# Third layer's input projection: two chunks of a gate as seven block products

## The chip, the cores and the metric

The kernel runs on one core of a Trainium2 chip. The metric is the device time of one execution in microseconds (us), the median of several runs. The engines of the core work side by side, each through its own list in order, and signal each other by semaphores: TensorE (PE; its weight loads are PEld), VectorE (DVE), ScalarE (ACT), GpSimd (POOL) and SyncE (SP), which issues most of the transfers from memory.

## The reference, cut to what matters

Three transformer layers on 256 rows of width 1024, all in float32. The third layer (`second_block`) begins with one wide projection, whose columns are then used for retention, for a block attention (MoBA) and for two sigmoid gates:

```python
h = rmsnorm(x, norm1_w[l])
proj = h @ w_in[l]
rq, rk, rv, rg, mq, mk, mv, ga, gb = jnp.split(proj, split_points, axis=-1)
...
mix = jax.nn.sigmoid(ga) * a + jax.nn.sigmoid(gb) * b
x = x + mix @ w_o[l]
```

`a` is the retention's output after `w_ret_out`, `b` the attention's after `w_moba_out`. The gate `ga` has 1024 columns, which are two chunks of 512.

## The kernel before

**Units.** Weights come in units of 128 x 2048 numbers (1 MB): for the projection a unit is half a chunk, 512 rows of W by 512 columns. SP loads units into a ring `raw` of three slots (`load`, L562), each by two transfers of 512 KB, as soon as the low half of the unit three places earlier in the ring has been made (`ring_slot_free`, L556). ScalarE makes the rounded high half (`split_high`, L774), after TensorE has used the unit three places earlier; VectorE makes the rest, the low half (`split_low`, L1271). A product of float32 precision is then three matmuls: x high by W high, x low by W high, x high by W low. For a tile of 128 rows, a block of four k and 512 columns that is 12 matmuls; a unit serves both row tiles, so it is 24.

**The stage.** `P2_COLS` (L190) orders the 13 chunks of the projection. TensorE's loop (L2475) goes over the 26 half chunks j = 0 to 25, chunk c = j // 2; each chunk fills two PSUM banks (`SETS[c % 2]`: banks 0 and 1, or 2 and 3), one for each row tile. Chunks 0 to 2 are the attention's q, k and v, 3 and 4 the retention's q and k, 5 and 6 its v, 7 and 8 its gate, 9 and 10 the gate `ga`, 11 and 12 the gate `gb`. Between the half chunks TensorE does the small work of attention and retention: logits and probabilities times V (`MOBA_L`, `MOBA_T`, `MOBA_PV`, L538: the last two pairs in the midst of j = 15), the transposes of the rotated q and k after j = 16 and 17 (they wait for `pv_low` 8 at L2499: the last lows of the attention's output, made by VectorE's `softmax_out`, L1387), the retention scores after j = 18 and the retention outputs after j = 20. ScalarE (L1208) and VectorE (L1783) have loops over the same j, with the high and low of the unit three ahead in each step, and the steps that belong to j ahead of or behind it. The order in these loops is written out by hand and is the order of execution on each engine.

**The seven-product form is already used** in the feed-forward stages (`ffn` on each engine): two steps of the hidden layer together are a 2 x 2 block product, rows 0 and 1 of x by two halves of the depth, two halves of the depth by two column blocks. Seven products of 12 matmuls on sums of the blocks take the place of eight. There the x sums (`x_sums`, L1458), the weight sums (T1, T2, T4 on VectorE; B12 + B22 by an adding transfer from GpSimd, `weight_sums`) and the sums of the products (U2, C12, C22) are steps of VectorE and ScalarE. Row tiles have different scales (1 / rms), which a sum over row tiles must respect: rows of tile 0 are first multiplied with the ratio of the scales, for which TensorE spreads a row of ratios over the partitions by one small matmul (`x_row_scales`).

**The arena** (L343 and on) is a part of on-chip memory that the stages use in turn: in this one it holds, in order, the softmax probabilities (`probs`, `probsT`), `m_sq`, `m_tok`, `gate_a` (whose place holds the attention's transposed q and k first), `m_v`, `gate_b`, `r_v`, `r_gate`, `r_a`.

Of the kernel before, what the change touches and what calls it, by code (L numbers as in the profile page):

```python
# [26 lines left out]
F32 = mybir.dt.float32  # L27
F32R = mybir.dt.float32r
ALU = mybir.AluOpType
# [116 lines left out]
def program(nc, x, norm_mix_g, norm_ffn_g, ev_w_in, ev_w_out, ev_q_norm_g, ev_k_norm_g, ev_pool_w,  # L146
# [43 lines left out]
    P2_COLS = (3072, 3584, 4096, 0, 512, 1024, 1536, 2048, 2560, 4608, 5120, 5632, 6144)  # L190
    U_P2 = [add_wide(W2, c) for c in P2_COLS]
    U_MOBA = add_tall(w_moba_out_2[0], range(2))
# [3 lines left out]
    N_UNITS = len(units)  # L196
    RING_UNITS = [n for n in range(N_UNITS) if not any(0 <= n - u < FFN_UNITS and FFN_ORDER[n - u][0] == "P" for u in U_FFN)]
    RING_AT = {n: m for m, n in enumerate(RING_UNITS)}
# [8 lines left out]
    with ExitStack() as ctx:  # L207
# [125 lines left out]

        take = Carve(SOFTMAX_END)
        m_sq = blocks(take(NT * 512), NT)
        m_tok = blocks(take(NT * 512), NT)
        gate_a = blocks(take(NT * D), NT)
        m_qT = gate_a[:, 0, :].rearrange("p (j t) -> p j t", j=4)
        m_kT = gate_a[:, 1, :].rearrange("p (j t) -> p j t", j=4)
        m_v = blocks(take(NT * 512), NT)  # L340
        gate_b = blocks(take(NT * D), NT)
        r_qT = gate_b[:, 0, :].rearrange("p (j t) -> p j t", j=4)
        r_kT = gate_b[:, 1, :].rearrange("p (j t) -> p j t", j=4)  # L343
        r_v = blocks(take(NT * D), NT)
        r_gate = blocks(take(NT * D), NT)

        r_tok = xn[:, :, :].rearrange("p t (b n) -> p b t n", b=2)
# [54 lines left out]
        mv_copied, rv_copied, rg_ready = sem("mv_copied"), sem("rv_copied"), sem("rg_ready")  # L402
        gates_ready = sem("gates_ready")
        rope_step, roped = sem("rope_step"), sem("roped")
        ropeT_ready, ropeT_copied = sem("ropeT_ready"), sem("ropeT_copied")
# [38 lines left out]
        def slot_tile(ring, n, k, cols):  # L444
# [10 lines left out]
                    (gates_ready, 6), (gates_ready, 8)]  # L455
        wide_chunks += [(u, c % 2, [P2_READS[c]]) for c, u in enumerate(U_P2)]

# [43 lines left out]
        def sums_made(f, p, i):  # L501

            return len(DVE_SUMS) * pair_seq(f, p) + DVE_SUMS.index(i) + 1

        def b12_block(p):
# [49 lines left out]
        def _(sp):  # L555
# [103 lines left out]
            for n in range(early):  # L659
                load(n)  # L660
                if n == U_POOL:
                    load_consts("causal", "keep", masks_in)
                if n == U_Q:
                    load_consts("bands", "bands", bands_in)
                if n == U_Q + 1:
                    load_consts("rope", "rope", rope_in)
            n = early
            while n < N_UNITS:
                if n in U_FFN:
                    load_ffn(U_FFN.index(n))  # L670
                    n += FFN_UNITS
                else:
                    load(n)
                    n += 1
# [9 lines left out]
        def _(pool):  # L684
# [65 lines left out]
            for e in (1, 2, 3, 4):  # L750
# [6 lines left out]
                if e in (1, 3):  # L757
                    weight_sums(e // 2)
            head_rstd((4, 5, 6, 7), 8)
            for t in range(NT):  # L760

# [11 lines left out]
        def _(act):  # L773
# [430 lines left out]
            x_high(4, 4)  # L1204
            split_high(U_P2[0] + 2)
            act.wait_ge(rstd_ready, 10)
            U = U_P2[0]
            for j in range(2 * len(U_P2)):  # L1208
                c, last = divmod(j, 2)
                if j in MOBA_T:  # L1210
                    pair_T(1, MOBA_T[j])
                for i in MOBA_PV.get(j, ()):
                    softmax_out(1, i)
                if last:
# [6 lines left out]
                    elif c in (5, 6):  # L1221
                        for t in range(NT):
                            copy_chunk(unit, t, r_v[:, t, (c - 5) * 512:(c - 4) * 512], rv_copied, 4)
                    elif c in (7, 8):
                        for t in range(NT):
                            copy_chunk(unit, t, r_gate[:, t, (c - 7) * 512:(c - 6) * 512], rg_ready, 4, ACT.Silu)
                    elif c >= 9:
                        g, half = divmod(c - 9, 2)
                        if half == 0 and g == 0:
                            act.wait_ge(logits_ready, 8)  # L1230
                        if half == 0 and g == 1:
                            act.wait_ge(rscore_ready, RET_HEADS)
                        for t in range(NT):
                            copy_chunk(unit, t, (gate_a, gate_b)[g][:, t, half * 512:(half + 1) * 512], gates_ready, 4, ACT.Sigmoid)
# [35 lines left out]
        def _(dve):  # L1270
# [509 lines left out]
            dve.wait_ge(rstd_ready, 10)  # L1780
            gn_steps = 0
            U = U_P2[0]
            for j in range(2 * len(U_P2)):  # L1783
                c, last = divmod(j, 2)
                if last and c < 2:
                    head_sums((4 + 2 * c, 5 + 2 * c), 8)
# [26 lines left out]
                if j in MOBA_SOFT:  # L1813
                    pair_norm(1, MOBA_SOFT[j])
                split_low(U + j + 3)
                if last and c < 2:
                    for t in range(NT):
                        if c == 1:
# [3 lines left out]
                                   head_rs[:, 4 + 2 * c + t, :].unsqueeze(2).to_broadcast([P, 8, HD]), 4).then_inc(head_normed, 1)  # L1822
                if j == 18:
                    dve.wait_ge(decay_in, 16)
                    for h in range(RET_HEADS):
                        dve.wait_ge(rscore_ready, h + 1)
                        nc.vector.tensor_tensor(r_a[:, h, :], bank(4 + h, 0, TRI), decay[:, h, :], ALU.mult).then_inc(decayed, 1)
                if j == 20:

                    for t in range(NT):  # L1830
                        for h in range(RET_HEADS):
                            dve.wait_ge(ro_ready, h + 1)
                            nc.vector.bn_stats(gn_stats[:, t, h, :], bank(4 + h, t * RET_DV, (t + 1) * RET_DV)).then_inc(gn_done, 1)
                        for h in range(RET_HEADS):
                            dve.wait_ge(gn_done, RET_HEADS * t + h + 1)
                            ins = nc.vector.bn_aggr(gn_mv[:, t, h, :], gn_stats[:, t, h, :])
                        ins.then_inc(gn_var_ready, 1)
                if j == 22:
# [53 lines left out]
        def _(pe):  # L1892
# [575 lines left out]
            def moba_logits(pairs):  # L2468
# [3 lines left out]
                for i in pairs:  # L2472
                    softmax_logits(M_LB[i % 2], m_qT[:, i, :], m_kT[:, i, :], True).then_inc(logits_ready, 1)

            for j in range(2 * len(U_P2)):  # L2475
                c, second = divmod(j, 2)
# [6 lines left out]

                wide(U_P2[c], second, xk=4 if j < 2 else None, mid=mid)
                if j in (3, 5):
                    f = (j - 3) // 2
                    for t in range(NT):
                        pe.wait_ge(head_normed, 4 + 2 * f + t + 1)
# [77 lines left out]
```

## Time and profile before

| what | value |
|---|---|
| three runs | 959.81 us median (959.67 to 960.73) |
| the profiled execution | 959.3 us, span 957.5 us |
| TensorE busy | 947.9 us, 99% of the span |
| VectorE, ScalarE, GpSimd busy | 769.1, 574.5, 73.7 us (80, 60, 8%) |
| the projection of the third layer | about 555.9 to 719.5 us of the span |
| granted TensorE clock, mean | 0.999 of full speed |

Times of rows are microseconds from the beginning of the span. A busy share is an average over the whole span; what a change in one stage is worth is read from that stage. TensorE's matmuls overlap in the records: one of 512 columns is shown with about 0.39 us, but the next begins 0.227 us after it. An idle mark in a row (in square brackets) says how long the engine stood before that row, and what ended it; a row without one began when the one before let it.

### The profile page before, as it was taken

What the parts mean: (1) busy time and instruction counts of PE and PEld (TensorE: products, weight loads), DVE (VectorE), ACT (ScalarE), POOL (GpSimd) and SP (SyncE); (2) the same over time, 40 slices, a digit from 0 to 9 for tenths busy, and PEclk for the clock granted to TensorE, in tenths of its full rate; (3) what the DMA queues carried; (4) which work ended last, traced back from release to release, by engine and by line L of the source; (5) the groups of instructions that cost most, each with busy time, mean ns of one, the idle gap of its engine ahead of it and who ended that gap; (6) DMA issues with size and microseconds to landing.
All of it is one profiled execution on the core that took longest, in us unless ns stands there. A gap on an engine that the chain in (4) does not pass through costs nothing.

```text
span 957.5 us, 11746 instructions
## 1 busy us (share of the span) xinstructions
PE 947.9 (99%) x4599; PEld 781.4 (82%) x4599; DVE 769.1 (80%) x793; ACT 574.5 (60%) x610; POOL 73.7 (8%) x85
## 2 busy tenths in 40 slices
PE   7999999999999999999999999999999999999998
PEld 6877888888888888888888888888888888888887
DVE  4978999989865777999989885963565779999995
ACT  7556676666655755676666655566344456665672
POOL 3511101101000000101101021000000001101010
PEclk9999999999999999999999999999999999999999
DMA  8645989785464436879786365446435485987751
GB/s 304 258 132 181 269 281 246 183 301 132 142 226 139 158 107 220 242 247 252 205 282 158 123 210 195 154 154 198 153 122 209 157 265 151 312 237 208 253 132 45
DMA packets 125159, 190.07 MB, mean 199 GB/s; under 512 B 7208, under 2 KB 87216, under 8 KB 125104
## 3 DMA queue, kind: packets, MB, share of 16 engines
q1 hardware_dynamic: 110992, 172.73, 53.6%
q0 software_dynamic: 13952, 16.52, 9.8%
q8 instruction: 37, 0.61, 0.2%
q14 instruction: 18, 0.15, 0.0%
q10 hardware_dynamic: 160, 0.07, 0.0%
HBM read 188.24 MB, written 1.05 MB: 198 GB/s over the span
## 4 chain that ended last, share of the span: by engine, by line
PE 94%; DVE 3%; ACT 1%; DMA 1%; issue 1%; POOL 0%; ACTq 0%; SPq 0%; DVEq 0%
PE psum L1903 27%; PE psum L1908 27%; PE psum L1904 27%; PE psum L2019 4%; PE psum L1896 2%; PE psum L1898 2%; PE psum L1897 2%; DVE arena L1683 1%; PE psum L2384 1%; DVE small L1682 1%; PE psum L2036 1%; DMA raw<-in_ev_w_in 1%; PE psum L2415 1%; ACT arena L855 1%; DVE low L1277 1%
## 5 line engine op out<-in xcount | busy, mean ns | idle before, releaser
L1277 DVE TENSOR_TENSOR low<-raw,high 128x2048 fp32r<-128x2048 f32 (+1 forms) x111 | 250.0, 2254 | 94.2 <-ACT high L783 94.1
L783 ACT ACTIVATE high<-raw 128x2048 fp32r<-128x2048 f32 (+1 forms) x113 | 213.6, 1890 | 91.0 <-PE psum L1908 83.9
L1903 PE MATMUL psum<-high,xh 128*128 128x512 f32 x664 | 264.2, 398 | 0.4 <-ACT high L798 0.3
L1904 PE MATMUL psum<-high,xl 128*128 128x512 f32 x664 | 259.0, 390 | 0.0
L788 ACT ACTIVATE high<-arena 128x2048 fp32r<-128x2048 f32 x84 | 161.0, 1917 | 69.1 <-PE psum L1908 64.8
L1283 DVE TENSOR_TENSOR low<-arena,high 128x2048 fp32r<-128x2048 f32 x84 | 191.6, 2287 | 6.0 <-ACT high L788 6.0
L1908 PE MATMUL psum<-low,xh 128*128 128x512 f32 x664 | 172.9, 390 | 0.0
L1903 PEld LDWEIGHTS psum<-high,xh 128*128 128x128 f32 x664 | 124.7, 188 | 27.9 <-issue 1.2
L1908 PEld LDWEIGHTS psum<-low,xh 128*128 128x128 f32 x664 | 124.3, 188 | 26.1 <-issue 0.3
L1904 PEld LDWEIGHTS psum<-high,xl 128*128 128x128 f32 x664 | 124.8, 188 | 24.5
L1903 PE MATMUL psum<-high,mh 128*128 128x512 f32 x248 | 99.2, 400 | 0.0
L1904 PE MATMUL psum<-high,ml 128*128 128x512 f32 x248 | 96.8, 391 | 0.0
L1903 PE MATMUL psum<-high,gh 128*128 128x512 f32 x240 | 93.7, 390 | 0.0
L1904 PE MATMUL psum<-high,gl 128*128 128x512 f32 x240 | 93.4, 389 | 0.0
L1908 PE MATMUL psum<-low,mh 128*128 128x512 f32 x248 | 65.2, 389 | 0.0
L1908 PE MATMUL psum<-low,gh 128*128 128x512 f32 x240 | 59.3, 389 | 0.0
L1903 PEld LDWEIGHTS psum<-high,mh 128*128 128x128 f32 x248 | 46.6, 188 | 10.5 <-ACT xn L938 0.8
L1908 PEld LDWEIGHTS psum<-low,mh 128*128 128x128 f32 x248 | 46.6, 188 | 9.9
L1904 PEld LDWEIGHTS psum<-high,ml 128*128 128x128 f32 x248 | 46.6, 188 | 9.1
L1908 PEld LDWEIGHTS psum<-low,gh 128*128 128x128 f32 x240 | 45.1, 188 | 9.3
L1903 PEld LDWEIGHTS psum<-high,gh 128*128 128x128 f32 x240 | 45.1, 188 | 9.3
L1904 PEld LDWEIGHTS psum<-high,gl 128*128 128x128 f32 x240 | 45.1, 188 | 9.3
(207 smaller groups left out, 1047.3 us busy)
## 6 DMA issues: line engine op xcount, KB each, us to landing
raw<-in_ffn_w SPq DMA_DIRECT2D x68, 512.0 KB, 6.3
arena<-in_ffn_w SPq DMA_DIRECT2D x64, 512.0 KB, 7.1
raw<-in_w_in SPq DMA_DIRECT2D x52, 512.0 KB, 4.6
raw<-in_od_w_qkv SPq DMA_DIRECT2D x24, 512.0 KB, 4.8
raw<-in_w_ffn_down SPq DMA_DIRECT2D x22, 512.0 KB, 6.2
arena<-in_ffn_w POOLq DMA_DIRECT2D x16, 512.0 KB, 7.5
arena<-in_w_ffn_gate SPq DMA_DIRECT2D x16, 512.0 KB, 6.4
arena<-in_w_ffn_up SPq DMA_DIRECT2D x16, 512.0 KB, 7.4
```

The source lines that it names most:

```text
L783: nc.scalar.activation(high[:, n % RING, 0:cols], raw[:, r, 0:cols], ACT.Copy).then_inc(high_ready, 1)
L788: nc.scalar.activation(high[:, n % RING, :], src, ACT.Copy).then_inc(high_ready, 1)
L855: nc.scalar.activation(p, p if a else bank(lb[b], c0, c1), ACT.Exp, scale=-1.0 if a else 1.0, bias=row_max[:, b, t:t + 1], accum_out=row_s ...
L1277: nc.vector.tensor_tensor(low[:, n % RING, 0:cols], raw[:, RING_AT[n] % RING, 0:cols], high[:, n % RING, 0:cols].bitcast(F32), ALU.subtrac ...
L1283: nc.vector.tensor_tensor(low[:, n % RING, :], src, high[:, n % RING, :].bitcast(F32), ALU.subtract).then_inc(low_ready, 1)
L1896: nc.tensor.matmul(out, sh, wh, start=start, stop=False, skip_group_check=True)
L1897: nc.tensor.matmul(out, sh, wl, start=False, stop=False, skip_group_check=True)
L1898: return nc.tensor.matmul(out, sl, wh, start=False, stop=stop, skip_group_check=True)
L1903: nc.tensor.matmul(out, sh, wh, start=start, stop=False, skip_group_check=True)
L1904: nc.tensor.matmul(out, sl, wh, start=False, stop=False, skip_group_check=True)
L1908: return nc.tensor.matmul(out, sh, slot_tile(low, n, k, cols)[:, c0:c1], start=False, stop=stop, skip_group_check=True)
L2019: ins = nc.tensor.transpose(bank(dst_bank, j * P, (j + 1) * P), src, ident)
```

## The change

The two chunks of `ga` (c = 9 and 10, j = 18 to 21) become one block product: A is x (rows of tile 0 and 1 by the two halves of the depth), B the four units (B11 and B21 of the first chunk, B12 and B22 of the second). Seven products, in the order 1, 5, 6, 2, 3, 7, 4, take the place of the four units of 24 matmuls; products 1, 2 and 3 use B11, B21 and B22 out of the ring, the others the sums T1 = B12 - B11, T2 = B22 + T1, T4 = B21 - T2 and B12 + B22 (the block of product 7), which lie in the arena. B12 is loaded by SP directly into the arena (`GA_X12`, over `probs`, `probsT` and part of `m_v`), and later GpSimd adds B22 to it by two adding transfers, so B22 is read twice. `m_v` moves up in the arena for that. The sums of x are made at the beginning of the stage (j = 1 to 4): four copies of the transposed x out of PSUM, the small matmul, five steps of VectorE, and their highs and lows into free halves of `mh`, `ml` and into `gh`, `gl`. Sums of products are added by VectorE; the sigmoids are written by ScalarE as the four blocks come. `p2_unit(j)` numbers the units behind the block product. In the diff below the parts follow in the order of the file: SP, GpSimd, ScalarE, VectorE, TensorE.

```diff
+    PAIR_ORDER = (1, 5, 6, 2, 3, 7, 4)
...
+        GA_X12, GA_XT2 = arena[:, 0:UNIT], arena[:, take.at:take.at + UNIT]
...
+            ga_block_read = {p2_unit(22): 1, p2_unit(23): 3, p2_unit(24): 2}
             while n < N_UNITS:
-                if n in U_FFN:
+                if n in ga_block_read:
+                    sp.wait_ge(ga_t_ready, ga_block_read[n])
+                if n == U_GA[7]:
+                    sp.wait_ge(pv_ready, 8)
+                    dst = GA_X12.rearrange("p (k c) -> p k c", k=4)
+                    for k0, cols, src in wide_src(W2, GA_COLS[1], 512, 0):
+                        sp.dma_start(dst[:, k0:k0 + 2, :], ...).then_inc(ga_b12_in, 16)
+                if not in_ring(n) and n in U_GA.values():
+                    n += 1
...
             head_rstd((4, 5, 6, 7), 8)
+            pool.wait_ge(ga_t_ready, 1)
+            for k0, cols, src in wide_src(W2, GA_COLS[1], 512, 4):
+                pool.dma_start(dst[:, k0:k0 + 2, :], ..., accum_op=ALU.add).then_inc(ga_t3_in, 16)
...
+                if j == 18:
+                    ga_done(1)
+                    act.wait_ge(low_ready, U_GA[5] + 1)
+                    nc.scalar.activation(ga_s1, bank(GA_C11), ACT.Copy, scale=x_ratio).then_inc(ga_s1_ready, 1)
+                    split_high(U_GA[2])
+                    continue
+                if j == 19:
+                    ga_done(5)
+                    nc.scalar.activation(ga_C22, bank(GA_C12), ACT.Copy, scale=r1).then_inc(ga_s5_ready, 1)
+                    split_high(U_GA[3])
+                    act.wait_ge(ga_t3_in, 32)
+                    block_high(U_GA[7], GA_X12)
+                    act.wait_ge(ga_u2_ready, 1)
+                    nc.scalar.activation(ga_C12, bank(GA_C2), ACT.Copy, scale=r1).then_inc(ga_u2_copied, 1)
+                    continue
+                if j == 20:
+                    act.wait_ge(ga_t_ready, 3)
+                    block_high(U_GA[4], GA_XT2)
+                    ga_done(2)
+                    ga_gate(0, 0, bank(GA_C11), r0)
+                    act.wait_ge(ga_c12_ready, 1)
+                    ga_gate(0, 1, ga_C12, 1.0)
+                    split_high(p2_unit(22))
+                    continue
...
-                split_high(U + j + 3)
+                if j == 16:
+                    act.wait_ge(ga_t_ready, 1)
+                    block_high(U_GA[5], GA_XT1)
+                elif j == 17:
+                    act.wait_ge(ga_t_ready, 2)
+                    block_high(U_GA[6], GA_XT2)
+                else:
+                    split_high(p2_unit(j) + 3)
...
+                if j == 18:
+                    b21 = ga_raw(2)
+                    dve.wait_ge(low_ready, U_GA[6] + 1)
+                    nc.vector.tensor_tensor(GA_XT2, b21, GA_XT2, ALU.subtract).then_inc(ga_t_ready, 1)
+                    split_low(U_GA[2])
+                    split_low(U_GA[3])
+                    dve.wait_ge(decay_in, 16)
...
+                if j == 19:
+                    ga_done(6)
+                    dve.wait_ge(ga_s1_ready, 1)
+                    nc.vector.tensor_tensor(bank(GA_C2), bank(GA_C2), ga_s1, ALU.add).then_inc(ga_u2_ready, 1)
+                    block_low(U_GA[7], GA_X12)
+                    continue
+                if j == 20:
+                    ga_done(3)
+                    dve.wait_ge(ga_u2_copied, 1)
+                    nc.vector.scalar_tensor_tensor(out=ga_C12, in0=bank(GA_C12), scalar=r1, in1=ga_C12, op0=ALU.mult, op1=ALU.add
+                                                   ).then_inc(ga_c12_ready, 1)
+                    block_low(U_GA[4], GA_XT2)
+                    split_low(p2_unit(22))
+                    continue
+                if j == 21:
+                    ga_done(7)
+                    dve.wait_ge(ga_s5_ready, 1)
+                    nc.vector.scalar_tensor_tensor(out=ga_C22, in0=bank(GA_C2), scalar=r1, in1=ga_C22, op0=ALU.mult, op1=ALU.add
+                                                   ).then_inc(ga_c22_ready, 1)
+                    split_low(p2_unit(23))
+                    retention_stats()
+                    split_low(p2_unit(24))
+                    continue
+                if j == 2:
+                    mx_sums()
+                if j == 4:
+                    mx_lows()
+                if j == 15:
+                    b11 = ga_raw(1)
+                    dve.wait_ge(ga_b12_in, 32)
+                    nc.vector.tensor_tensor(GA_XT1, GA_X12, b11, ALU.subtract).then_inc(ga_t_ready, 1)
+                if j == 16:
+                    b22 = ga_raw(3)
+                    dve.wait_ge(ga_t_ready, 1)
+                    nc.vector.tensor_tensor(GA_XT2, b22, GA_XT1, ALU.add).then_inc(ga_t_ready, 1)
                 if last and c < 2:
                     head_sums((4 + 2 * c, 5 + 2 * c), 8)
                 if j in MOBA_SOFT:
                     pair_max(1, MOBA_SOFT[j], M_LB[MOBA_SOFT[j] % 2])
                 for i in MOBA_PV.get(j, ()):
                     softmax_out(1, i)
...
+            def ga_products(step):
+                if step == 0:
+                    pe.wait_ge(rg_ready, 1)
+                    ga_product(1, GA_C11, *ga_x(0, 0), True, False)
+                    pe.wait_ge(rg_ready, 2)
+                    pe.wait_ge(mx_low, 2)
+                    ga_product(5, GA_C12, *ga_sum(1, 1), True, False)
+                elif step == 1:
+                    pe.wait_ge(rg_ready, 3)
+                    ga_product(6, GA_C2, *ga_sum(0, 0), True, False)
+                    pe.wait_ge(ga_s1_ready, 1)
+                    ga_product(2, GA_C11, *ga_x(0, 1), False, True)
+                elif step == 2:
+                    pe.wait_ge(ga_s5_ready, 1)
+                    ga_product(3, GA_C12, *ga_sum(0, 1), False, True)
+                    pe.wait_ge(ga_u2_copied, 1)
+                    ga_product(7, GA_C2, *ga_sum(1, 0), False, True)
+                else:
+                    pe.wait_ge(ga_c22_ready, 1)
+                    ga_product(4, GA_C2, *ga_x(1, 1), False, True)
...
+                if j == 1:
+                    pe.wait_ge(mx_diag, 1)
+                    pe.wait_ge(mx_copied, 4)
+                    nc.tensor.matmul(bank(5, 0, P), m_ones, m_diag, ...).then_inc(mx_rbc, 1)
```

## Rows read from the trace of the kernel before

**Rows 1.** The page's head: span and number of instructions.
```profile
span 957.5 us, 11746 instructions
```
**Rows 2.** Windows of time: start:end, length, busy us (instructions) of PE, PEld, DVE, ACT, POOL, clock, DMA.
```profile
555.00:655.00 100.00, 99.93 (x514) 82.01 (x514) 68.62 (x115) 57.29 (x83) 8.64 (x9) 1.00 0.53 175
```
**Rows 3.** TensorE's timeline, 650 to 692: start, us, engine, line, operation, count, [idle before].
```profile
650.05 1.53 PE L2060 MATMUL psum<-arena 128*64 128x128 f32 x24
...
655.32 0.39 PE L1903 MATMUL psum<-high,xh 128*128 128x512 f32 x1
...
660.76 1.04 PE L2019 MATMUL psum<-cst,xn 128*128 128x128 f32 x8
661.55 0.47 PE L1903 MATMUL psum<-high,xh 128*128 128x512 f32 x1
...
686.97 0.59 PE L2515 MATMUL psum<-arena 128*128 128x256 f32 x2
...
691.96 0.58 PE L1903 MATMUL psum<-high,xh 128*128 128x512 f32 x1
```
**Rows 4.** The chain that ended last, in a feed-forward stage: start, us, what.
```profile
468.76 0.91 PE psum L1908 x4
471.48 0.91 PE psum L1908 x4
```
**Rows 5.** TensorE's timeline around the small matmul of the first feed-forward stage.
```profile
101.67 0.38 PE L2114 MATMUL psum<-arena 128*128 128x128 f32 x2
...
102.12 0.40 PE L1904 MATMUL psum<-high,xl 128*128 128x512 f32 x1
```
**Rows 6.** VectorE's sums in the feed-forward stages, by line: duration ns min/median/max, first and last start.
```profile
L1442 DVE TENSOR_TENSOR arena<-arena x12: 2281/2286/2292, 106.8 to 908.8; 128x2048 f32<-128x2048 f32 x12
...
L1463 DVE TENSOR_TENSOR arena<-arena,psum x3: 1221/1221/1222, 102.1 to 791.0; 128x1024 f32<-128x1024 f32 x3
```
**Rows 7.** SP's timeline: single issues of transfers in two bursts.
```profile
653.02 0.37 SPq L568 DMA_DIRECT2D raw<-in_w_in  x1
653.43 0.47 SPq L568 DMA_DIRECT2D raw<-in_w_in  x1
...
483.93 0.33 SPq L586 DMA_DIRECT2D raw<-in_ffn_w  x1
...
485.25 0.43 SPq L586 DMA_DIRECT2D raw<-in_ffn_w  x1
```
**Rows 8.** VectorE's timeline, 650 to 659.
```profile
650.70 2.29 DVE L1277 TENSOR_TENSOR low<-raw,high 128x2048 fp32r<-128x2048 f32 x1 [3.66 <-ACT high L783]
652.91 0.75 DVE L1389 TENSOR_TENSOR ml<-psum,mh 128x256 fp32r<-128x256 f32 x2
658.04 2.29 DVE L1277 TENSOR_TENSOR low<-raw,high 128x2048 fp32r<-128x2048 f32 x1 [4.38 <-ACT high L783]
```
**Rows 9.** Issue to landing (last number, us) of the transfers issued 653.02, 653.43 and 485.25.
```profile
raw<-in_w_in SPq DMA_DIRECT2D x1, 512.0 KB, 3.9
raw<-in_w_in SPq DMA_DIRECT2D x1, 512.0 KB, 4.8
...
raw<-in_ffn_w SPq DMA_DIRECT2D x1, 512.0 KB, 6.1
```
**Rows 10.** ScalarE's timeline at the first gate: table load, sigmoids, high.
```profile
679.05 1.28 ACT L846 ACT_TABLE_LOAD   x1 [3.43 <-PE psum L1908]
...
682.31 1.91 ACT L783 ACTIVATE high<-raw 128x2048 fp32r<-128x2048 f32 x1
```
**Rows 11.** The page's transfers from GpSimd's queue: count, size, median us to landing.
```profile
arena<-in_ffn_w POOLq DMA_DIRECT2D x16, 512.0 KB, 7.5
```
**Rows 12.** Windows of time at the end of the span; the third number from the right is the clock.
```profile
954.30:956.40 2.10, 0.00 (x0) 0.00 (x0) 0.69 (x1) 0.00 (x0) 0.00 (x0) 1.00 0.59 224
956.40:957.40 1.00, 0.00 (x0) 0.00 (x0) 0.00 (x0) 0.00 (x0) 0.00 (x0) 0.51 0.15 53
```
**Rows 13.** TensorE's timeline at the beginning: the first sixteen transposes.
```profile
4.56 3.39 PE L2219 MATMUL psum<-cst,xs 128*128 128x128 f32 x16
```

More of the change, by code:

```diff
@@ L196, in program, with in_ring @@
     N_UNITS = len(units)
-    RING_UNITS = [n for n in range(N_UNITS) if not any(0 <= n - u < FFN_UNITS and FFN_ORDER[n - u][0] == "P" for u in U_FFN)]
+    def in_ring(n):
+        for u in U_FFN:
+            if 0 <= n - u < FFN_UNITS:
+                return FFN_ORDER[n - u][0] != "P"
+        return units[n] is not None
+    RING_UNITS = [n for n in range(N_UNITS) if in_ring(n)]
     RING_AT = {n: m for m, n in enumerate(RING_UNITS)}
@@ L455, in program @@
                     (gates_ready, 6), (gates_ready, 8)]
-        wide_chunks += [(u, c % 2, [P2_READS[c]]) for c, u in enumerate(U_P2)]
+        wide_chunks += [(u, c % 2, [P2_READS[c]]) for c, u in enumerate(U_P2) if not 0 <= c - P2_PAIR < 2]
+        GA_BANKS = GA_C11, GA_C12, GA_C2 = 2, 3, 0
         def reads_before(unit):
@@ L1783, in _ @@
             for j in range(2 * len(U_P2)):
                 c, last = divmod(j, 2)
+                if j == 18:
[5 more added lines that the diff above has]
+                    dve.wait_ge(decay_in, 16)
+                    for h in range(RET_HEADS):
+                        dve.wait_ge(rscore_ready, h + 1)
+                        nc.vector.tensor_tensor(r_a[:, h, :], bank(4 + h, 0, TRI), decay[:, h, :], ALU.mult).then_inc(decayed, 1)
+                    continue
@@ L1822, in _ @@
                                    head_rs[:, 4 + 2 * c + t, :].unsqueeze(2).to_broadcast([P, 8, HD]), 4).then_inc(head_normed, 1)
[L1823 to L1837, printed above, removed]
                 if j == 22:
@@ L2473, in moba_logits, with ga_product, ga_x, ga_sum @@
                     softmax_logits(M_LB[i % 2], m_qT[:, i, :], m_kT[:, i, :], True).then_inc(logits_ready, 1)
+            def ga_product(i, out, sh, sl, start, stop):
+                n = U_GA[i]
+                pe.wait_ge(high_ready, n + 1)
+                for k in range(4):
+                    with_high(bank(out), n, k, 512, sh[:, k, :], sl[:, k, :], 0, 512, start and k == 0)
+                pe.wait_ge(low_ready, n + 1)
+                for k in range(4):
+                    ins = with_low(bank(out), n, k, 512, sh[:, k, :], 0, 512, stop and k == 3)
+                ins.then_inc(unit_used, 1)
+            def ga_x(t, q):
+                s = (slice(None), slice(4 * q, 4 * q + 4), slice(t * P, (t + 1) * P))
+                return xh[s], xl[s]
+            def ga_sum(t, q):
+                c = slice(t * P, (t + 1) * P)
+                if q == 0:
+                    return mh[:, 4:8, c], ml[:, 4:8, c]
+                return gh[:].rearrange("p a b n -> p (a b) n")[:, :, c], gl[:].rearrange("p a b n -> p (a b) n")[:, :, c]
+            def ga_products(step):
[15 more added lines that the diff above has]
+                    ga_product(7, GA_C2, *ga_sum(1, 0), False, True)
+                else:
+                    pe.wait_ge(ga_c22_ready, 1)
+                    ga_product(4, GA_C2, *ga_x(1, 1), False, True)
+            GA_FREED = ((gates_ready, 1), (ga_c12_ready, 1)), ((gates_ready, 4), (rg_ready, 4))
             for j in range(2 * len(U_P2)):
```

126 lines of the change are left out of this document (114 added, 12 removed).

## The prediction

> **What bounds the kernel now.** I read the page's busy shares first, then the stretch of the third layer's projection, then TensorE's timeline in it. The profiled execution took 959.3 us, of which 957.5 are the span [rows 1]; the median of the three runs is 959.81, so what I sum against 959.3 is carried over to the median by adding 0.5. In the first 100 us of the stage TensorE is busy 99.93 of 100 us, VectorE 68.6, ScalarE 57.3 [rows 2]: one engine is full, the others have room. In the timeline of the part that changes, no TensorE row carries an idle mark [rows 3]; a half chunk of 24 matmuls takes 5.44 us (655.32 to 660.76), then come the transposes of the rotated queries (0.79), the next half, and so on. So here the time is the number of TensorE instructions times their pitch, as long as nothing that TensorE waits for comes later than it does now. Both halves of that sentence have to be checked.
>
> **What is removed.** Two chunks of a gate are four half chunks: 4 x 24 = 96 matmuls of 512 columns. Seven products of 12 are 84. The same seven-product form runs in the feed-forward stages; one product there ends 2.72 us after the one before (468.76 to 471.48) [rows 4], which is 12 x 0.2267, the same pitch as 5.44 / 24. So 12 x 0.2267 = **2.72 us** less on the path. The transposes, retention scores and retention outputs (686.97 to 691.96, 4.99 us) stay between the products [rows 3].
>
> **What is added on TensorE.** One small matmul after j = 1 spreads the ratio of the two row scales. Its twin in the feed-forward stage stands at 101.67, and the second 512-column matmul behind it starts at 102.12, 0.45 later where 0.23 is usual [rows 5]: **0.22 us**.
>
> **What is added on the other engines early in the stage.** VectorE gets five steps of sums of x (1.22 for the scaling [rows 6], four of about half that: some 4 us at j = 2), two lows of 1024 columns (some 2.5 us at j = 4) and about 1 us of small steps ahead of the loop; ScalarE gets four copies out of PSUM and two highs, some 4 us. That is below a quarter of VectorE's 31 free us in that stretch [rows 2], and the highs and lows are made two half chunks ahead, so a delay of 3 to 4 us at j = 2 to 4 uses up part of some 8 us and is gone by j = 5. I cost it at nothing; if the cover failed it would be at most those 4 us once.
>
> **What is added as a wait.** This decides. At j = 15 VectorE makes the first sum, B12 - B11, and for it waits for B12 (ga_b12_in). B12 goes into the part of the arena that holds the softmax probabilities, so SP may load it only after the last probs x V product (pv_ready 8), and in SP's order it stands behind the load of B22. In the kernel before, the load at that place of the ring goes out at 653.02 and 653.43 [rows 7], released by the low half that VectorE began at 650.70 [rows 8]. pv_ready 8 is reached at about 651.6 (650.05 + 1.53) [rows 3], so B12's two transfers follow at about 653.9 and 654.3. When do they land? Alone, a pair lands 3.9 and 4.8 us after its issues, at 656.92 and 658.23: 1.31 apart [rows 7, 9]. Two more of the same size behind them land at 658.23 + 2 x 1.31 = 660.85. A burst of four in a feed-forward stage bears it out: first issue 483.93, fourth landing 485.25 + 6.1 = 491.35, 7.42 after the first issue [rows 7, 9]; from 653.02 that is 660.44. I take 660.6, between 660.4 and 660.9.
>
> VectorE works in order. Behind the waiting sum stand the two lows of the attention output (652.91 in the kernel before, 0.75 us) and the low of unit B11. The first of these make pv_low 8, and TensorE waits for pv_low 8 ahead of the transposes of the rotated queries after j = 16. In the kernel before that is satisfied 7 us early (652.91 + 0.75 = 653.66 against 660.76) [rows 3, 8]. With the sum in front: 660.6 + 2.2 (a sum of this size takes 2.29 [rows 6], and the next instruction starts 2.21 after its start, 650.70 to 652.91 [rows 8]) + 0.75 + about 0.1 of signals = 663.65. TensorE stands from 660.76 to 663.65: **2.9 us**, between 2.7 and 3.2. (The 0.22 us of the small matmul shift both sides alike.)
>
> [...]
>
> **What is queued behind, and does it hold?** From there on I ran each engine's list forward in the trace's durations (high 1.9 [rows 10], low 2.2 in a row, TensorE 2.72 a product). Products 1 and 5 would start at 670.8 and 673.5, 6, 2, 3 and 7 at 678.8 to 687.0, the retention outputs at 689.7, product 4 at 694.7. Highs and lows keep ahead of every product by 2 us or more: T4 and the lows of B21 and B22 by 681.6, decay by 683.6, the sum U2 by 684.3. The thinnest place is product 4: it waits for C22, which VectorE makes behind the low of the next unit, whose high ScalarE makes behind a table load of 1.28 [rows 10] and two sigmoids; I get C22 at 694.4, 0.3 us early. Loads of the next units are released earlier than now. POOL's adding transfers (B22 into B12) go out at about 663 and are needed at 679: covered, even at twice the 7.5 us of such a transfer in the feed-forward stages [rows 11]. Past the stage nothing moves but by the shift. I cost all this at nothing.
>
> **Sum without more:** -2.72 + 0.22 + 2.9 = +0.4 us: 959.7 for a profiled run, **960.2** as a median. The gain is there and the wait eats it.
>
> **What the stop does to TensorE's clock.** In the stage TensorE does not stop, and its granted clock is 1.00 [rows 2]. The one fall that the trace shows: its last matmul ends at 954.3, the stretch to 956.4 is still 1.00, the next 0.51, that is 1.2 instead of 2.4 GHz [rows 12]. So there 2.1 us without work were enough, and this stop is 2.9. What a start at the lower level costs: the first sixteen transposes take 3.39 us [rows 13], where eight take 0.79 later [rows 3], sixteen 1.58: 1.8 us more. (The clock column still says 1.00 there.) Part of a slow stretch may lie in the stop itself and cost nothing, so 0.9 to 1.8; I take 1.3.
> The Trainium skill, TensorE: Matmul & The Clock Gate, section HAM oscillation, says the same as a rule: waits for transfers between groups of matmuls send the array back to its low clock, and the next group starts slowly. By it the time is the one with the fall, without it the one without; no row of this kernel shows a stop of this length amid matmuls.
>
> **The rivals.**
> - *The stop comes, and the clock falls* (my forecast): 960.2 + 1.3 = **961.5**, between 960.9 and 962.3.
> - *The stop comes, the clock holds*: 960.2, between 959.9 and 960.5. For it: the only fall seen came when all work had ended, and nothing shows that a stop amid dense matmuls is treated alike.
> - *No stop, faster*: if B12 landed by about 657.9, as a lone pair does, the sum would be done and the two lows written by 660.8, and TensorE would not wait: 959.81 - 2.72 + 0.22 = 957.3. Against it: the pair ahead alone occupies the transfers until 658.23 [rows 7, 9]. It decides at 657.9; a landing between gives the values between.
> - *A second stop, clearly slower*: C22 late for product 4. It needs only 0.3 us more on the chain high, table load, two sigmoids, high, low; a second table load on ScalarE (1.28) [rows 10] would do it, adding 1 to 1.3: 962.8 with the fall.
> - *It does not do what it says*: fewer matmuls but at a longer pitch. The same form keeps the pitch in the feed-forward stages [rows 4]; I give it nothing of its own.
>
> **How the numbers follow.** Chances: fall 0.43, no fall 0.30, no or little stop 0.15, second stop 0.12. About 0.2% (1.9 us) is what a measurement of this kernel can tell from no change: below 957.9 is faster, above 961.7 slower. Faster: nearly all of the third case, 0.13. Slower: two fifths of the first (0.17) and nearly all of the last: 0.29. Within: 0.58. The range leaves out most of the third case and half of the last: 958.3 to 962.8. The likeliest case's own range is 960.9 to 962.3.
>
> **What would show it.** In the profile of the changed kernel: 84 matmuls between j = 18 and j = 21 at a pitch of 0.227; an idle mark of 2.7 to 3.2 us on TensorE's transposes after j = 16, released by VectorE's lows of the attention output; VectorE idle from about 653 to 660.6, ended by a transfer into the arena; granted clock 1.00 or a stretch near 0.5 right behind the stop; C22 ahead of product 4. The prediction is wrong if B12 lands before 658, if TensorE's stop is elsewhere, or if the products wait for lows.

## The result and the profile after

| | before | after |
|---|---|---|
| runs, median | 959.85 us (18 executions, 959.39 to 962.4) | 962.04 us (18 executions, 960.20 to 962.91) |
| the profiled execution | 959.3, span 957.5 | 962.16, span 960.3 |
| TensorE busy | 947.9 us | 948.0 us |

The ratio is 1.0018 with a 95% interval of 1.0012 to 1.0025; the medians differ by 2.19 us (0.23%). The changed kernel is slower, by about as much as can be told from no change; the prediction had given "slower" a chance of 0.29 and "within" 0.58. The forecast was 961.5, with 958.3 to 962.8 as its range.

The executions of the changed kernel fall into two groups by the mean granted clock of their records. Five have 1.000: 960.20 to 961.35, median 960.58. Thirteen have 0.998: 961.37 to 962.91, median 962.17. So there is a part that every execution has (960.58 against 959.85, +0.7 us) and a part of 1.6 us that most have. The profiled one is of the second group.

First the projection's windows (start:end, length, busy us and instructions of PE, PEld, DVE, ACT, POOL, clock, DMA share, GB/s). The first answers [rows 2].

```profile
555.00:655.00 100.00, 99.92 (x515) 82.04 (x514) 74.72 (x125) 61.40 (x90) 9.78 (x9) 1.00 0.53 175
655.00:720.00 65.00, 61.85 (x280) 51.51 (x279) 48.30 (x51) 35.42 (x31) 6.84 (x6) 0.97 0.53 162
```

In the first 100 us TensorE is as full as before; VectorE took 6.1 us more and ScalarE 4.1, and that cost TensorE nothing. In the rest 3.15 us of TensorE's time are missing, and the clock is 0.97. TensorE's timeline (start, us, line, operation, idle before) has one idle mark there, in the place of the 660.76 row of [rows 3]:

```profile
659.60 1.97 PE L2100 MATMUL psum<-low,xh 128*128 128x512 f32 x8
664.72 1.42 PE L2211 MATMUL psum<-cst,xn 128*128 128x128 f32 x8 [3.15 <-DVE ml L1496]
665.79 0.78 PE L2095 MATMUL psum<-high,xh 128*128 128x512 f32 x1
666.37 0.63 PE L2096 MATMUL psum<-high,xl 128*128 128x512 f32 x1
666.79 0.63 PE L2095 MATMUL psum<-high,xh 128*128 128x512 f32 x1
667.22 0.63 PE L2096 MATMUL psum<-high,xl 128*128 128x512 f32 x1
...
668.86 0.39 PE L2096 MATMUL psum<-high,xl 128*128 128x512 f32 x1
669.08 1.09 PE L2100 MATMUL psum<-low,xh 128*128 128x512 f32 x4
```

The releaser is line 1496, VectorE's low of the attention's output (line 1389 in the kernel before). Behind the stop the next matmuls start 0.42 to 0.43 apart, and from 668.86 on 0.22 apart again: half the rate, then the full one. VectorE's timeline says why the low came late; it answers [rows 8].

```profile
651.35 2.29 DVE L1384 TENSOR_TENSOR low<-raw,high 128x2048 fp32r<-128x2048 f32 x1 [3.66 <-ACT high L837]
661.71 2.29 DVE L1982 TENSOR_TENSOR arena<-arena,raw 128x2048 f32<-128x2048 f32 x1 [8.06 <-DMA arena<-in_w_in]
663.92 0.75 DVE L1496 TENSOR_TENSOR ml<-psum,mh 128x256 fp32r<-128x256 f32 x2
```

VectorE ended a unit's low at 653.6. For the two lows that TensorE needs it had nothing to wait for, but the sum T1 (line 1982) stood ahead of them in its list. That waited 8.06 us for a transfer into the arena. SP's timeline (its issues) shows where that transfer stood in the queue: the first row is B22's two transfers, the second B12's.

```profile
653.67 0.88 SPq L608 DMA_DIRECT2D raw<-in_w_in  x2
654.60 0.98 SPq L716 DMA_DIRECT2D arena<-in_w_in  x2
```

And the transfers (last number: us from issue to landing) of B12, issued at 654.60 and 655.11:

```profile
arena<-in_w_in SPq DMA_DIRECT2D x1, 512.0 KB, 5.7
arena<-in_w_in SPq DMA_DIRECT2D x1, 512.0 KB, 6.5
```

655.11 + 6.5 = 661.61, and the sum began at 661.71. Last, the granted clock from the stop on, in windows with the columns as above:

```profile
664.00:665.30 1.30, 0.58 (x5) 0.58 (x6) 1.30 (x4) 1.27 (x1) 1.00 (x2) 1.00 0.00 0
665.30:668.70 3.40, 3.40 (x12) 2.82 (x11) 3.40 (x2) 1.62 (x3) 1.47 (x2) 0.51 0.76 106
668.70:672.00 3.30, 3.30 (x16) 2.73 (x15) 2.57 (x2) 0.69 (x1) 0.00 (x0) 0.99 1.08 200
```

It falls only when TensorE works again, stays at the lower of its two levels (1.2 GHz) for 3.4 us, and is back at 2.4 at 668.7.

The products themselves are as forecast. The last four matmuls of four successive products (TensorE's timeline) stand 2.72 us apart, as in [rows 4]:

```profile
683.53 1.07 PE L2100 MATMUL psum<-low,mh 128*128 128x512 f32 x4
686.25 1.07 PE L2100 MATMUL psum<-low,xh 128*128 128x512 f32 x4
688.97 1.07 PE L2100 MATMUL psum<-low,gh 128*128 128x512 f32 x4
691.69 1.07 PE L2100 MATMUL psum<-low,mh 128*128 128x512 f32 x4
```

### The profile page after: what moved, and what is told of

The parts are those of the page before. It is cut to its first block, busy times and chain, and to the rows that moved or that the text cites. A ratio compares the mean times of both kernels' runs of the same rounds, so it can differ in the third digit from the quotient of the medians.

```text
span 960.3 us, 11779 instructions
## 1 busy us (share of the span) xinstructions
PE 948.0 (99%) x4589; PEld 781.8 (81%) x4589; DVE 790.6 (82%) x813; ACT 585.3 (61%) x622; POOL 79.5 (8%) x87
## 4 chain that ended last, share of the span: by engine, by line
PE 93%; DVE 3%; ACT 1%; DMA 1%; issue 0%; POOL 0%; SPq 0%; ACTq 0%; DVEq 0%
PE psum L2095 27%; PE psum L2096 26%; PE psum L2100 26%; PE psum L2211 4%; PE psum L2088 2%; PE psum L2090 2%; PE psum L2089 2%; DVE arena L1790 1%; DVE low L1384 1%; DMA arena<-in_w_in 1%; PE psum L2576 1%; DVE small L1789 1%; PE psum L2228 1%; PE psum L2607 1%; ACT arena L909 1%; DVE arena L1783 0%
## 5 line engine op out<-in xcount | busy, mean ns | idle before, releaser
L2095 PE MATMUL psum<-high,xh 128*128 128x512 f32 x644 | 257.2, 399 | 0.2
L2096 PE MATMUL psum<-high,xl 128*128 128x512 f32 x644 | 252.0, 391 | 0.0
L842 ACT ACTIVATE high<-arena 128x2048 fp32r<-128x2048 f32 x88 | 168.6, 1916 | 77.4 <-PE psum L2100 68.3
L1390 DVE TENSOR_TENSOR low<-arena,high 128x2048 fp32r<-128x2048 f32 x88 | 200.6, 2284 | 10.2 <-ACT high L842 10.2
L2100 PE MATMUL psum<-low,xh 128*128 128x512 f32 x644 | 167.9, 391 | 0.0
L2095 PEld LDWEIGHTS psum<-high,xh 128*128 128x128 f32 x644 | 121.5, 189 | 26.6 <-issue 1.2
L2100 PEld LDWEIGHTS psum<-low,xh 128*128 128x128 f32 x644 | 120.5, 188 | 25.4 <-issue 0.3
L2096 PEld LDWEIGHTS psum<-high,xl 128*128 128x128 f32 x644 | 121.6, 189 | 23.9
L2095 PE MATMUL psum<-high,mh 128*128 128x512 f32 x256 | 102.4, 400 | 0.0
L2096 PE MATMUL psum<-high,ml 128*128 128x512 f32 x256 | 100.0, 390 | 0.0
```

Of the source, the lines that this page charges most:

```text
L842: nc.scalar.activation(high[:, n % RING, :], src, ACT.Copy).then_inc(high_ready, 1)
L1390: nc.vector.tensor_tensor(low[:, n % RING, :], src, high[:, n % RING, :].bitcast(F32), ALU.subtract).then_inc(low_ready, 1)
L2095: nc.tensor.matmul(out, sh, wh, start=start, stop=False, skip_group_check=True)
L2096: nc.tensor.matmul(out, sl, wh, start=False, stop=False, skip_group_check=True)
L2100: return nc.tensor.matmul(out, sh, slot_tile(low, n, k, cols)[:, c0:c1], start=False, stop=stop, skip_group_check=True)
```

## The experiments

The theory: twelve matmuls are saved (2.7 us) and nothing else in the change costs anything, but the sum T1 holds VectorE's lows of the attention's output behind a transfer, TensorE stands some 3 us, and in most executions its clock then falls. The rivals: that the extra work on VectorE, ScalarE or GpSimd costs part of it, that the products save less than their count, and that the half rate behind the stop is something other than what the stop did. Seven kernels follow. The first four start from the changed kernel, e5 and e6 from the kernel before, e7 joins e1 and e2.

### e1: the two lows ahead of the waiting sum

```diff
-                if j == 15:
-                    b11 = ga_raw(1)
-                    dve.wait_ge(ga_b12_in, 32)
-                    nc.vector.tensor_tensor(GA_XT1, GA_X12, b11, ALU.subtract).then_inc(ga_t_ready, 1)
...
                 for i in MOBA_PV.get(j, ()):
                     softmax_out(1, i)
+                if j == 15:
+                    b11 = ga_raw(1)
+                    dve.wait_ge(ga_b12_in, 32)
+                    nc.vector.tensor_tensor(GA_XT1, GA_X12, b11, ALU.subtract).then_inc(ga_t_ready, 1)
```

> Only change from the changed kernel: on VectorE at j = 15 the two lows of the attention output stand ahead of the sum B12 - B11 instead of behind it. Theory (the sum's wait for B12 holds back pv_low 8, and TensorE stands for it): the sum still begins at about 661.7, but TensorE's stop of 3.15 us behind j = 16 is gone, the granted clock is 1.00 in all executions, and the time is 959.85 - 2.72 + 0.22 = 957.4; with up to 0.5 us of waiting for C22 ahead of product 4, since that chain keeps its start on VectorE while TensorE comes 3 us earlier: 957.4 to 957.9. Rival (the time goes to the added work of VectorE and ScalarE or to the transfers, and the stop would turn up at another place): 960 to 962, as the changed kernel.

Measured: 957.40 us (956.52 to 958.08, 9 executions) against 959.88 of the kernel before in the same set; ratio 0.9973, 0.9963 to 0.9983. The clock is 1.000 in all nine. VectorE's timeline, then TensorE's:

```profile
653.90 0.75 DVE L1496 TENSOR_TENSOR ml<-psum,mh 128x256 fp32r<-128x256 f32 x2
661.80 2.29 DVE L1992 TENSOR_TENSOR arena<-arena,raw 128x2048 f32<-128x2048 f32 x1 [7.16 <-DMA arena<-in_w_in]
```

```profile
659.94 1.98 PE L2100 MATMUL psum<-low,xh 128*128 128x512 f32 x8
661.76 1.04 PE L2211 MATMUL psum<-cst,xn 128*128 128x128 f32 x8
662.55 0.47 PE L2095 MATMUL psum<-high,xh 128*128 128x512 f32 x1
...
664.48 1.08 PE L2100 MATMUL psum<-low,xh 128*128 128x512 f32 x4
```

The transfer and the wait for it are still there (7.16 us), the sum starts no earlier (661.80), and the transposes have no idle mark. So it is not the late sum that costs but what is queued behind it. From the first transpose to the last four matmuls of the first group there are 2.72 us here (661.76 to 664.48) and 4.36 in the changed kernel (664.72 to 669.08): **1.64 us** is what the lower clock took there, and the two groups of executions differ by 1.6.

The same rows give the length of the stop without the idle mark. From the last eight matmuls to the transposes it is 1.82 us here (659.94 to 661.76) and 5.12 in the changed kernel (659.60 to 664.72), so the transposes came **3.30 us** late. The idle mark of 3.15 counts from the end at which the last matmul is shown, and that lies 0.15 behind the place where the transposes begin when nothing holds them. The whole difference to the changed kernel is 962.04 - 957.40 = 4.64 by the medians, and 962.17 - 957.40 = 4.77 for executions with the fall; stop and clock give 3.30 + 1.64 = 4.94.

### e2: B12 loaded ahead of B22

```diff
-                if n == U_GA[7]:
+                if n == U_GA[3]:
                     sp.wait_ge(pv_ready, 8)
```

> Only change from the changed kernel: SP issues the load of B12 ahead of that of B22 instead of behind it; VectorE's order stays as changed. Theory (B12 is late because it stands behind B22's two transfers): B12 goes out when pv_ready reaches 8, some 1.5 us earlier, and lands as a lone pair some 5 us later, near 657.5; the sum ends near 660, the lows of the attention output near 660.7, before TensorE asks for them at about 661.5: no stop, granted clock 1.00, 957.4 to 957.9. Rival (transfers do not hold each other up, the wait has another cause): the sum begins near 661 as before, 960 to 962.

Measured: 958.04 us (957.37 to 958.82, 11 executions); ratio 0.9980, 0.9971 to 0.9989; clock 1.000 in all. The transfers of B12, then VectorE's timeline:

```profile
arena<-in_w_in SPq DMA_DIRECT2D x2, 512.0 KB, 4.0
```

```profile
658.77 2.29 DVE L1982 TENSOR_TENSOR arena<-arena,raw 128x2048 f32<-128x2048 f32 x1 [3.57 <-DMA arena<-in_w_in]
660.98 0.75 DVE L1496 TENSOR_TENSOR ml<-psum,mh 128x256 fp32r<-128x256 f32 x2
```

The engine's order is the changed kernel's, only the place in SP's queue is another. The lows end at 661.7, TensorE's transposes stand at 662.98 without an idle mark. So B12 as the first pair lands in time, which is the condition of the prediction's case without a stop; it gives 958.04 where 957.3 was worked out, and where 957.4 to 957.9 was expected for this run (what the difference is stands under e7).

### e3: B12 between the halves of B22

```diff
+                if n == U_GA[3]:
...
+                    sp.dma_start(<first half of B22>).then_inc(landed[r], 16)
                     sp.wait_ge(pv_ready, 8)
                     <the two transfers of B12>
+                    sp.dma_start(<second half of B22>).then_inc(landed[r], 16)
+                    n += 1
+                    continue
```

> Only change from the changed kernel: SP issues the first half of B22, then both transfers of B12, then the second half of B22. B12 is third instead of fourth in the burst and lands 1.3 us earlier, so the stop of TensorE is 1.3 to 1.9 us instead of 3.15. Theory (time follows the stop one to one, and the clock falls only behind the longer stop): 960.5 - 1.3 = 959.2 with the clock at 1.00 in all or nearly all executions. Rival (any stop of over a microsecond drops the clock): 1.6 us more in most executions, 960.8.

Measured: 959.08 us (958.47 to 959.9, 11 executions); ratio 0.9993, 0.9984 to 1.0002; clock 1.000 in all 11. TensorE's timeline:

```profile
663.98 1.09 PE L2219 MATMUL psum<-cst,xn 128*128 128x128 f32 x8 [1.71 <-DVE ml L1504]
...
666.76 1.07 PE L2108 MATMUL psum<-low,xh 128*128 128x512 f32 x4
```

One transfer ahead instead of two leaves a stop of 1.71 us, and from the transposes to the last four matmuls it is 2.78 us, against 2.72 without a stop: here the stop costs its own length and the clock holds. 957.4 + 1.7 = 959.1.

### e4: two more transfers ahead

```diff
                     sp.wait_ge(pv_ready, 8)
+                    extra = GA_XT2.rearrange("p (k c) -> p k c", k=4)
+                    for k0, cols, src in wide_src(W2, GA_COLS[1], 512, 0):
+                        sp.dma_start(extra[:, k0:k0 + 2, :], ...).then_inc(ga_b12_in, 16)
...
-                    dve.wait_ge(ga_b12_in, 32)
+                    dve.wait_ge(ga_b12_in, 64)
```

> Only change from the changed kernel: two more transfers of 512 KB, into a part of the arena that is not read, stand between B22 and B12, and the sum waits for them too. Theory: B12 lands 2.6 us later, the stop grows from 3.15 to about 5.8 us, and the clock falls in every execution: 960.5 + 2.6 + 1.6 = 964.7, all executions within half a microsecond. Rival (the fall of the clock has nothing to do with the stop): 960.5 + 2.6 = 963.1 where it holds, and two groups of times as in the changed kernel.

Measured: 964.83 us (964.66 to 966.09, 5 executions); ratio 1.0058, 1.0045 to 1.0070; clock 0.996 in all five. TensorE's timeline, then the granted clock:

```profile
666.40 1.97 PE L2214 MATMUL psum<-cst,xn 128*128 128x128 f32 x8 [5.56 <-DVE ml L1499]
668.02 0.78 PE L2098 MATMUL psum<-high,xh 128*128 128x512 f32 x1
...
671.58 1.28 PE L2103 MATMUL psum<-low,xh 128*128 128x512 f32 x4
```

```profile
665.10:666.40 1.30, 0.00 (x1) 0.01 (x1) 1.30 (x4) 0.69 (x1) 0.43 (x1) 0.52 0.00 0
666.40:672.00 5.60, 5.60 (x17) 4.74 (x18) 5.60 (x3) 2.34 (x3) 2.04 (x2) 0.50 0.74 124
```

The stop grew by 2.4 us, and here the clock is down within the stop already and stays down until 672.0. The way from the transposes to the last four matmuls took 5.18 us (666.40 to 671.58), 2.46 more than without a stop. 957.4 + 5.56 + 2.46 = 965.4, inside the measured range, 0.6 above its median. The longer stop cost more on both counts. The expectation put the executions within half a microsecond of each other; they lie 1.4 us apart.

### e5: the sums of x alone

The kernel before, with the four copies, the small matmul, the five sums, the highs and lows of the sums, and nothing that uses them.

```diff
+                    nc.scalar.activation(m_x[...], bank(XT_BANKS[t][q])..., ACT.Copy).then_inc(mx_copied, 1)
...
+                if j == 2:
+                    mx_sums()
+                if j == 4:
+                    mx_lows()
...
+                    nc.tensor.matmul(bank(5, 0, P), m_ones, m_diag, ...).then_inc(mx_rbc, 1)
```

> The kernel before with the preparation alone: copies of x, the small matmul, the five steps of sums, their highs and lows, all made and not used; the gate's two chunks stay 96 matmuls. Theory (the preparation lies beside TensorE but for the small matmul): 959.88 + 0.22 = 960.1, so the lows-first kernel at 957.4 is 2.7 us, twelve matmuls, below it. Rival (VectorE's 7 us of added work come through): up to 4 us more, 962 to 964, and then the seven products would have gained more than twelve matmuls.

Measured: 959.79 us (959.49 to 960.79, 11 executions) against 959.87; ratio 0.9998, 0.9989 to 1.0007. The stage's window, and TensorE's timeline at the small matmul:

```profile
555.00:655.00 100.00, 99.93 (x515) 81.98 (x515) 75.29 (x127) 61.24 (x90) 9.78 (x9) 1.00 0.53 175
```

```profile
567.88 0.38 PE L2535 MATMUL psum<-arena 128*128 128x128 f32 x2
...
568.34 0.40 PE L1951 MATMUL psum<-high,xl 128*128 128x512 f32 x1
```

VectorE is as busy as in the changed kernel (75.29, against 68.62 in [rows 2]) and TensorE as full as before. The preparation is hidden; its one visible piece is the small matmul, 0.46 to the second matmul behind it where 0.23 is usual, and that lies inside the scatter of the medians. e1 lies 2.4 us below this kernel and e7 2.8: the twelve matmuls, 2.72 by their pitch.

### e6: the wait alone

The kernel before, with its 24 matmuls for every unit, and only the load of B12 behind pv_ready 8 and a subtraction that waits for it ahead of the two lows. Nothing uses the difference.

```diff
+                if n == U_P2[0] + 21:
+                    sp.wait_ge(pv_ready, 8)
+                    <the two transfers of B12 into arena[:, 0:UNIT]>
...
+                if j == 15:
...
+                    dve.wait_ge(ga_b12_in, 32)
+                    nc.vector.tensor_tensor(<gate_a>, arena[:, 0:UNIT], raw[:, r, :], ALU.subtract)
                 for i in MOBA_PV.get(j, ()):
```

> The kernel before with the wait alone: SP loads B12 into the arena behind pv_ready 8, after the load that stands in B22's place, and VectorE subtracts the raw B11 from it at j = 15 ahead of the two lows of the attention output; the result is not used, and the two chunks stay 96 matmuls. Theory: TensorE stops for 2.9 to 3.2 us behind j = 16, and the clock falls in most executions: 959.88 + 3.1 = 963.0 where it holds, 964.6 where it falls, median 964.5. Rival (the fall belongs to the block products or the adding transfers): 963.0 with the clock at 1.00 in all. Rival (the stop comes from the products' own chains): 959.9.

Measured: 964.92 us (962.70 to 965.5, 5 executions); ratio 1.0047, 1.0034 to 1.0059. The clock is 0.998 in four (964.85 to 965.5) and 0.999 in the one at 962.70. TensorE's timeline:

```profile
664.94 1.30 PE L2031 MATMUL psum<-cst,xn 128*128 128x128 f32 x8 [3.04 <-DVE ml L1395]
...
669.29 1.07 PE L1920 MATMUL psum<-low,xh 128*128 128x512 f32 x4
```

Nearly the same stop (3.04) and the same stretch behind it (664.94 to 669.29, 4.35 us, 1.63 more than without a stop) come with no block product in the kernel. 959.87 + 3.04 + 1.63 = 964.5, against 964.92; the one at 962.70 is where the stop alone would put it, 959.87 + 3.04 = 962.9.

### e7: both repairs

e1 and e2 together.

> Both edits in one: the lows of the attention output ahead of the sum, and the load of B12 ahead of that of B22. Either alone takes the stop away, so together they should give no more: 957.4, if the 0.6 us between the two kernels' medians (957.4 and 958.04) are scatter of the executions or belong to VectorE's order. If the order of the loads itself costs the 0.6 us: 958.0.

Measured: 957.00 us (956.72 to 957.51, 5 executions) against 959.87; ratio 0.9969, 0.9956 to 0.9981; clock 1.000 in all. TensorE's timeline has no idle mark:

```profile
660.89 1.03 PE L2211 MATMUL psum<-cst,xn 128*128 128x128 f32 x8
```

It is 2.9 us faster than the kernel before and 5.0 faster than the changed one. Against e1 it is 0.4 lower with executions that overlap (956.52 to 958.08 there): putting VectorE's order right is enough, the load order adds nothing that can be told. The 0.6 us between e1 and e2 does not come from the load order either, as far as the profiles tell. In those of e1, e2 and e7, in this order, VectorE's last low ahead of all that the three do differently stands at:

```profile
651.69 2.29 DVE L1384 TENSOR_TENSOR low<-raw,high 128x2048 fp32r<-128x2048 f32 x1 [3.66 <-ACT high L837]
```

```profile
652.91 2.29 DVE L1384 TENSOR_TENSOR low<-raw,high 128x2048 fp32r<-128x2048 f32 x1 [3.66 <-ACT high L837]
```

```profile
650.82 2.29 DVE L1384 TENSOR_TENSOR low<-raw,high 128x2048 fp32r<-128x2048 f32 x1 [3.66 <-ACT high L837]
```

The profiled executions took 957.49, 958.72 and 956.72 us, with spans of 955.7, 956.9 and 954.8, and from this low to the end of the span it is 304.0 us in each. So in these executions the whole difference lies ahead of the place where the kernels differ; that it does so in the medians too is not shown.

## Why the prediction was right, and where its sizes were off

**The terms that stand.** The matmuls: 2.72 forecast, 2.4 and 2.8 by e1 and e7 against e5. The small matmul: 0.22, measured 0.23 (568.34 - 567.88 less the usual 0.23). The other engines' work at nothing: e5, 959.79 against 959.87. All that lies behind the stop at nothing: in e1 and e7 TensorE is busy without a gap from 655 to 720.

**The stop.** Its place, its cause and its releaser are those of the prediction: the transposes of the rotated q, held by the lows of the attention's output, held by T1, held by B12 at the end of four transfers. e1 (order), e2 and e3 (place in the queue) and e6 (the wait without the products) each show one link. Its size was 2.9, between 2.7 and 3.2. The idle mark is 3.15, but the prediction had counted from the place where the transposes would have begun, and by that count the stop is 3.30, just beyond the range. The mis-sized term is the landing of the fourth transfer. From the first issue it took 661.61 - 653.67 = 7.94 us; the prediction had 7.4 from the feed-forward burst [rows 7, 9] and 7.8 from two pairs in a row, and took 7.6. B12's issues came at 654.60 and 655.11, at about the distance from the first that the prediction had for the pair's beginning (0.9), but the second 0.51 behind the first instead of 0.4.

**The clock.** The forecast was a fall at 1.3, between 0.9 and 1.8, at a chance somewhat over that of none. It fell in 13 of the 18 executions, at 1.64 in the timeline and 1.6 between the groups. The prediction left room for a part of the slow stretch to lie within the stop, where it costs nothing; none of it did. The stretch of 3.4 us began 0.6 us after TensorE had started again, and about half of it was lost. Hence a value near the upper end. That end, 1.8, came from sixteen transposes at the beginning of the kernel, for which the clock column says 1.00. In e4 eight transposes at a granted clock of 0.50 take 1.62 us (666.40 to 668.02), about half of the 3.39 of those sixteen, so the row was as slow as one at the lower clock; why the column says 1.00 there stays open. The rival without a fall is not refuted but is the other five: 960.58, where it had 960.2 (its range ended at 960.5). One run could have shown either, and nothing in the prediction could tell which: that the median lies among the executions with the fall is in part luck, for the prediction had them at 0.43 against 0.30. The Trainium skill, TensorE: Matmul & The Clock Gate, section HAM oscillation, tells of waits of some 3 to 5 us for transfers between groups of matmuls, behind which every next group starts at the low clock. The trace agrees with it for 5.56 us in all five executions of e4, for 3.04 to 3.15 us in most but not in all, and there the fall came 0.6 to 0.8 us into the next group; the 1.71 us of e3, at which the clock held each time, is shorter than the waits of which the page tells.

**The sum.** From the profiled execution of before to that of after it is 2.86 us. -2.72 + 0.22 + 3.30 + 1.64 = 2.44; another 0.38 lies ahead of the change, since the stage's first low stands at 561.43 against 561.05, and that leaves 0.04. The median of 962.04 lies 0.5 above the 961.5: the stop (by 0.4) and the clock (by 0.3) had both been put too low, and the executions without a fall take a little off the median. The forecast's 0.2% mark was at 961.7, and the likeliest case lay on both sides of it; the result is just beyond.

**The thinnest place** was C22 ahead of product 4, forecast at 0.3 us early. VectorE's and TensorE's timelines:

```profile
696.10 0.75 DVE L1969 SCALAR_TENSOR_TENSOR arena<-psum,small,arena 128x512 f32<-128x512 f32 x1
```

```profile
697.59 0.58 PE L2095 MATMUL psum<-high,xh 128*128 128x512 f32 x1
```

It was ready at 696.85, 0.7 early; the second stop did not come, here or in e1, where the product starts without an idle mark too. GpSimd's adding transfers were issued from 664.30 on and took 7.8 us; ScalarE reads their sum at 684.70, and what that row waited for is TensorE. They are covered, as costed.

```profile
684.70 1.92 ACT L842 ACTIVATE high<-arena 128x2048 fp32r<-128x2048 f32 x1 [2.93 <-PE psum L2100]
```

## What to carry to other kernels

An operation that waits for a transfer holds everything behind it on its engine, so ask of every added wait not who needs its result but what is queued behind it; here moving four lines below a loop turned 2.2 us lost into 2.5 us won. When a transfer's landing decides, count what is issued ahead of it on the queue and take the end of the range that makes it late. A stop of TensorE is to be costed with what its clock does afterwards, and the effect told as a share of executions, for one profile shows only one of the two outcomes. Before two profiles are compared by their length, take off what already differs ahead of the change: between e1 and e2 that was all of the 1.2 us.

## What the runs showed of the hardware

One and the same kernel gives two outcomes. Where the profile shows a stop of 3.15 or 3.04 us, the granted clock fell in 17 of 23 executions (13 of 18 of the changed kernel, 4 of 5 of e6); where it shows 1.71 us, in none of 11; where it shows 5.56 us, in all five. The stop is read from one execution of each kernel. That it was as long in those without a fall is inferred from their times: 960.58 - 957.40 = 3.2 us. A fall cost 1.63 and 1.64 us behind stops of 3.04 and 3.15, and 2.46 behind the one of 5.56. For e6 the one at 962.70 is counted as without a fall, by its time. What decides within one kernel was not found.

The clock fell late. In windows of 0.2 us, of the changed kernel, e6 and e4 in this order:

```profile
665.20:665.40 0.20, 0.20 (x4) 0.20 (x3) 0.20 (x1) 0.20 (x1) 0.20 (x2) 0.85 0.00 0
665.40:665.60 0.20, 0.20 (x3) 0.20 (x2) 0.20 (x1) 0.20 (x1) 0.20 (x2) 0.50 0.00 0
```

```profile
665.60:665.80 0.20, 0.20 (x3) 0.20 (x2) 0.20 (x1) 0.17 (x1) 0.00 (x0) 0.72 0.00 0
```

```profile
665.00:665.20 0.20, 0.00 (x0) 0.00 (x0) 0.20 (x1) 0.00 (x0) 0.00 (x0) 0.90 0.00 0
```

The stops had begun at 661.57, 661.90 and 660.84 (the start of the transposes less the idle mark), so TensorE's full clock outlived the last matmul by 3.8, 3.8 and 4.3 us, and in the first two cases it fell in the midst of the new work. At the end of the kernel before it had been about 2.1 [rows 12]. The low stretches lasted 3.4, 3.4 and 6.8 us.

Four transfers of 512 KB issued within 1.5 us on SP's queue landed their last 7.94 us after the first issue; the pair issued first in that place (e2) took 4.0 us each at the median.
